# mLSTM stage of a hybrid attention and mLSTM block: output projected two steps behind the scores in place of three, numerators in two buffers, the turning at the end of the norm's step

## The chip, the core and the metric

The kernel runs on one core of one Trainium2 chip. The metric is the device time of one execution in microseconds (us), the median of several runs. The engines of the core are named as the profile names them: PE is TensorE (PEld its weight loads), ACT is ScalarE, DVE is VectorE, POOL is GpSimd, SP is SyncE, which issues the DMAs here. Each engine works through its own list of instructions in order; they meet at semaphores.

## What is computed

One layer of a streaming encoder for 2048 tokens of width 1024, all in float32. An input projection feeds stick-breaking attention (8 heads of 64) and an mLSTM (4 heads of 128); both results are normed per head, gated, joined, projected, normed and added to the residual; a gated embedding follows. The stage of this change holds the mLSTM, the norms and the output projection:

```python
for i in range(DEPTH):
    ...
    num = jnp.einsum('bhcls,bhcsv->bhclv', scores, v) + carry_scale[..., None] * jnp.einsum('bhcld,bhcvd->bhclv', q, c_prev)
    ...
    h = num / jnp.maximum(jnp.abs(den), jnp.exp(-m_t))[..., None]
    ...
    y_sb = _head_rmsnorm(_merge_heads(y_sb), sb_norm_w[i], SB_HEADS) * jax.nn.silu(sb_z)
    ...
    y_ml = jax.nn.sigmoid(ml_o) * _merge_heads(y_ml)
    y_ml = _head_rmsnorm(y_ml, ml_norm_w[i], ML_HEADS) * jax.nn.silu(ml_z)
    y = jnp.concatenate([y_sb, y_ml], axis=-1) @ w_out[i]
    h = h + _rmsnorm(y, post_norm_w[i])
```

## The kernel before

The program runs four stages one after the other: input projection, attention with the late part of the input projection, mLSTM with the output projection, layer embedding. The change touches the third, `mlstm_and_output_projection` (from L1364). Its work is cut into 16 chunks of 128 tokens. Each engine has a function `step(c, s)`, called for c from 0 to 18, where s is the parity of c; the first six calls and the last three are written out, the ten between are a loop of five turns with two steps each. A step holds parts of up to four chunks, told apart by lags: chunk c gets its scores, chunk c - 1 its norms (`NORM_LAG`), chunk c - 2 is turned (`TURN_LAG`), chunk c - 3 is projected, normed again, added to the residual and stored (`LAG`). The order of the calls in each `step` is the order of the engine's work; nothing else sorts it. `until` is a wait for a semaphore's count.

On TensorE, `score` (L1527) makes the scores and turned keys of two heads, `combine` (L1547) the three products of two heads with the state, the values and the weighted keys, `turn` (L1569) transposes one half of a chunk's normed rows into `turned`, a single PSUM bank of 512 columns, and `project` (L1578) makes one half of the output's columns with 24 matmuls: 8 pieces of the contraction, and for each the products low by high, high by low and high by high of a split into two float32r parts. `project` waits for both halves of the split, `yT_lo_done`.

On ScalarE, `weigh` and `carry` serve the scores, `high` (L1635) rounds the turned half to its high part, `squash` makes the sigmoids of the gates, `square` the squares for the norms, and `evacuate` (L1658) takes one half of the output out of PSUM (squares with their sum, then a copy). On VectorE, `low` (L1743) makes the low part and so frees `turned` (the next `turn` waits for it), `norm_heads` (L1760) scales the attention's rows and then gates the mLSTM's, `numerator` (L1776) adds the two parts of the numerators and updates the state, `divide` (L1791) divides and gates, `post` (L1812) applies the second norm. On GpSimd, `head_norms` (L1692) makes the inverse roots and the attention's gate product, `post_norm` the second norm's root, `add_residual` (L1720) adds x, `gate` (L1703) multiplies the gates. There is one buffer `num` for the numerators, so `numerator` of chunk c waits until the norm of chunk c - 1 has read it (`ml_gated`).

Of the kernel before, what the change touches and what calls it, by code (L numbers as in the profile page):

```python
# [5 lines left out]
P = 128  # L6
# [4 lines left out]
ACT = mybir.ActivationFunctionType  # L11
# [1352 lines left out]
def mlstm_and_output_projection(nc, ml, x, w_hi, w_lo, post_norm_w, ml_t, proj_n, y_rows,  # L1364
# [5 lines left out]
    with ExitStack() as ctx:  # L1370
# [33 lines left out]
        num = sb("c_num", [P, H, DV + 3])  # L1404
# [51 lines left out]
        NORM_LAG, TURN_LAG, LAG = 1, 2, 3  # L1456
        FIRST = 2 * LAG

        def steps(fori, step):
# [6 lines left out]
            for c in range(TOK, TOK + LAG):  # L1466
                step(c, c % 2)
# [16 lines left out]
        def _(sp):  # L1484
            def step(c, s):
# [16 lines left out]
                if has(c, LAG):  # L1502
# [3 lines left out]
                    if has(c, LAG + 1):  # L1506
                        store(d - 1, 1 - sd)
# [18 lines left out]
        def _(pe):  # L1526
# [60 lines left out]
            def step(c, s):  # L1587
# [3 lines left out]
                if has(c, TURN_LAG):  # L1591
                    turn(c - TURN_LAG, st, 0)
                if has(c, LAG):
                    project(c - LAG, sd, 0)
                if has(c, 0):
                    score(c, s, 1)
                    combine(c, s, 0)
                if has(c, TURN_LAG):
                    turn(c - TURN_LAG, st, 1)
                if has(c, LAG):  # L1600
                    project(c - LAG, sd, 1)
                if has(c, 0):
                    combine(c, s, 1)
# [4 lines left out]
        def _(act):  # L1608
# [39 lines left out]
            def square(b, s):  # L1648
# [6 lines left out]
                nc.scalar.activation(squares[:, SB_WIDTH:], num[:, :, 0:ML_DIM], ACT.Square, scale=ML_DIM ** -0.5)\  # L1655
# [11 lines left out]
            def step(c, s):  # L1667
# [3 lines left out]
                if has(c, TURN_LAG):  # L1671
                    high(c - TURN_LAG, st, 0)
# [4 lines left out]
                if has(c, 0):  # L1677
                    weigh(c, 1)
                    squash(c, s)
                    carry(c, 0)  # L1680
                if has(c, TURN_LAG):
                    high(c - TURN_LAG, st, 1)
                if has(c, LAG):
                    evacuate(c - LAG, sd, 1)
                if has(c, 0):
                    carry(c, 1)
# [4 lines left out]
        def _(pool):  # L1691
# [33 lines left out]
            def step(c, s):  # L1725
                if has(c, NORM_LAG):
                    head_norms(c - NORM_LAG, (s - NORM_LAG) % 2)
                if has(c, LAG):
                    post_norm(c - LAG)
                    add_residual(c - LAG, (s - LAG) % 2)  # L1730
# [6 lines left out]
        def _(dve):  # L1737
# [22 lines left out]
            def norm_heads(b, s):  # L1760
# [5 lines left out]
                                        ALU.mult).then_inc(scaled_done, 1)  # L1766
                until(dve, silu_done, b + 1)
                for h in range(H):
                    i = nc.vector.scalar_tensor_tensor(
                        out=y[s][:, SB_WIDTH + h * ML_DIM:SB_WIDTH + (h + 1) * ML_DIM], in0=num[:, h, 0:ML_DIM],  # L1770
# [5 lines left out]
            def numerator(c, p):  # L1776
# [3 lines left out]
                until(dve, ml_gated, c)  # L1780
# [341 lines left out]
```

## Time and profile before

| what | us |
|---|---|
| median of 3 runs (1872.56 to 1876.22) | 1875.04 |
| the profiled execution | 1874.27 |
| its span, from the first instruction to the last | 1872.5 |
| the mLSTM stage in it, from the first scores to the last matmul | 303.5 |

The stage runs from 1303.1 us to 1606.6 us of the span. Steps 0 to 3 begin at 1303.10, 1315.24, 1329.38 and 1345.06, step 4 at 1362.59; from there a step takes 17.0 us. The last scores are in step 15, which ends at 1566.67; steps 16 to 18 hold the tail. In the rows below, `L1574` is a line of the kernel before, `c_yT_lo<-c_turned,c_yT_hi` says what an instruction writes and reads, x4 how many like it were merged into the row, and a bracket gives the idle time of the engine ahead of it and what ended it. The granted TensorE clock (PEclk) is a share of the full 2.4 GHz; 0.50 is 1.2 GHz.

### The profile page before, as it was taken

The numbers are of one execution on the slowest core, as the hardware profiler recorded it, in microseconds if no ns is written. First come the engines' busy times: TensorE is split into PE (matmuls) and PEld (weight loads), VectorE is DVE, ScalarE is ACT, GpSimd is POOL, SyncE is SP. The second block draws the span as 40 slices with busy tenths as digits, with TensorE's granted clock in tenths as the row PEclk, the third lists the DMA queues.
The fourth block names the chain that finished last, engine by engine and source line by source line (L and its number), as shares of the span: only waits on it lengthen the run. The fifth ranks groups of instructions, "written<-read, shape, count | busy, mean of one in ns | idle before, by whom it ended". The sixth has DMA issues, their size and how long they took to land. (4 is left out here: it accounts for less than half of the span.)

```text
span 1872.5 us, 28255 instructions
## 1 busy us (share of the span) xinstructions
PE 1779.1 (95%) x8972; PEld 1448.8 (77%) x8972; DVE 1132.0 (60%) x1768; ACT 976.2 (52%) x2029; POOL 733.0 (39%) x972
## 2 busy tenths in 40 slices
PE   5999999999789999999999999996699999699998
PEld 4888888878478888888888888885588887588887
DVE  5531213455469888878897988785666655333333
ACT  4321212322267787878777878775667674311111
POOL 2100000000136767777777777775345555100000
PEclk9999999999999999999999999997799999899999
DMA  5657786121393647463746475532445453422221
GB/s 170 168 169 204 223 206 188 45 90 45 102 283 130 200 130 239 126 195 122 229 129 191 136 234 183 164 96 85 152 158 184 154 181 117 143 76 76 76 76 45
DMA packets 193386, 277.13 MB, mean 148 GB/s; under 512 B 66716, under 2 KB 128412, under 8 KB 184184
## 3 DMA queue, kind: packets, MB, share of 16 engines
q1 hardware_dynamic: 189592, 259.95, 45.6%
q0 software_dynamic: 3248, 12.62, 1.9%
q10 hardware_dynamic: 432, 3.15, 0.5%
q8 instruction: 59, 0.97, 0.2%
q14 instruction: 55, 0.45, 0.1%
HBM read 187.41 MB, written 88.26 MB: 147 GB/s over the span
## 5 line engine op out<-in xcount | busy, mean ns | idle before, releaser
L966 PE MATMUL b_late<-w_split,spare 128*128 128x512 f32 x1536 | 437.1, 412 | 1.0 <-ACT b_p_out L1048 0.6
L748 POOL TENSOR_TENSOR b_a_lo<-b_aT,b_a_hi 128x512 fp32r<-128x512 f32 (+1 forms) x320 | 367.6, 1149 | 25.6
L1120 DVE TENSOR_TENSOR_SCAN b_buf<-b_y,b_buf 128x511 f32<-128x511 f32 (+2 forms) x320 | 357.8, 1118 | 9.2
L966 PEld LDWEIGHTS b_late<-w_split,spare 128*128 128x128 f32 x1536 | 265.8, 190 | 43.4 <-issue 1.9
L746 POOL CAST b_a_hi<-b_aT 128x512 fp32r<-128x512 f32 (+1 forms) x320 | 182.4, 570 | 201.7 <-PE b_o L942 154.1
L1130 DVE SCALAR_TENSOR_TENSOR b_buf<-b_buf,b_y 128x512 f32<-128x512 f32 (+2 forms) x320 | 189.2, 591 | 113.8 <-PE b_y L928 111.6
L522 PE MATMUL a_po<-uT_hi,w_split 128*128 128x512 f32 x768 | 241.7, 396 | 2.1 <-DVE w_split L395 2.1
L1034 ACT ACTIVATE b_buf<-b_y 128x512 f32<-128x512 f32 (+2 forms) x320 | 171.4, 536 | 84.6 <-PE b_y L922 82.7
L1025 ACT ACTIVATE b_aT<-b_turned 128x512 f32<-128x512 f32 (+1 forms) x320 | 170.6, 533 | 75.0 <-POOL b_a_lo L748 71.7
L1036 ACT ACTIVATE b_buf<-b_buf 128x512 f32<-128x512 f32 (+2 forms) x320 | 181.9, 568 | 10.1
L904 PE MATMUL b_turned<-b_ident,b_buf 128*128 128x128 f32 x1088 | 172.3, 274 | 1.3 <-ACT b_aT L1025 1.3
L522 PEld LDWEIGHTS a_po<-uT_hi,w_split 128*128 128x128 f32 x768 | 145.4, 189 | 34.8 <-DVE w_split L395 2.5
L522 PE MATMUL a_po<-uT_lo,w_split 128*128 128x512 f32 x384 | 151.4, 394 | 0.0
L402 DVE SCALAR_TENSOR_TENSOR stage_lo<-a_po,stage_hi 128x512 fp32r<-128x512 f32 x48 | 33.2, 692 | 186.2 <-ACT stage_hi L317 186.2
L904 PEld LDWEIGHTS b_turned<-b_ident,b_buf 128*128 128x128 f32 x1088 | 126.6, 141 | 24.2 <-issue 2.9
L317 ACT ACTIVATE stage_hi<-a_po 128x512 fp32r<-128x512 f32 x48 | 28.7, 598 | 210.2 <-PE a_po L522 147.1
L193 POOL DMA_DIRECT2D w_raw<-in_w_in x5 | 4.5, 893 | 302.9 <-DVE w_split L395 302.8
L1971 PE MATMUL d_product<-w_split,d_hT_lo 128*128 128x512 f32 x256 | 103.7, 405 | 3.5 <-DVE spare L1279 3.3
L1583 PE MATMUL c_out<-w_split,c_yT_lo 128*128 128x512 f32 x256 | 104.1, 407 | 0.0
L1971 PE MATMUL d_product<-spare,d_hT_hi 128*128 128x512 f32 x256 | 101.9, 398 | 0.0
L1971 PE MATMUL d_product<-w_split,d_hT_hi 128*128 128x512 f32 x256 | 101.9, 398 | 0.0
L1583 PE MATMUL c_out<-spare,c_yT_hi 128*128 128x512 f32 x256 | 101.5, 396 | 0.0
(227 smaller groups left out, 3437.1 us busy)
## 6 DMA issues: line engine op xcount, KB each, us to landing
spare<-u_pair SPq DMA_DIRECT2D x61, 1024.0 KB, 5.3
proj_n<-b_p_out SPq DMA_DIRECT2D x64, 256.0 KB, 5.7
c_gates<-proj_n SPq DMA_DIRECT2D x16, 768.0 KB, 4.4
w_raw<-in_w_in POOLq DMA_DIRECT2D x5, 2048.0 KB, 10.5
x_in<-in_x SPq DMA_DIRECT2D x16, 512.0 KB, 4.3
qk_hi<-stage_hi SPq DMA_DIRECT2D x32, 256.0 KB, 2.6
qk_lo<-stage_lo SPq DMA_DIRECT2D x32, 256.0 KB, 3.2
u_pair<-uT_hi SPq DMA_DIRECT2D x16, 512.0 KB, 4.1
```

The costliest lines, as they stand in the source:

```text
L522: mm = pe.matmul(po[t][:], lhsT, rhs, start=(k == 0 and n == 0), stop=(k == KT - 1 and n == 2))
L746: nc.gpsimd.tensor_copy(hi[:, cols], raw).then_inc(hi_done, 1)
L748: nc.gpsimd.tensor_tensor(lo[:, cols], raw, hi[:, cols].bitcast(F32), ALU.subtract).then_inc(lo_done, 1)
L904: mm = pe.transpose(turned[slot % 2][:, r * P:(r + 1) * P], buf[(tile + r) % BUFS][:, key:key + P], ident[:])
L966: mm = pe.matmul(late[:], u_in[f % US][:, u_part, k, :], w[:, k, :], start=(i == 0), stop=(i == PASSES - 1))
L1025: nc.scalar.activation(aT[m % 2][:, cols], turned[slot_of_job[m] % 2][:, cols], ACT.Exp)\
L1034: nc.scalar.activation(b, y[u % YS][:, cols], ACT.Exp).then_inc(e_done, 1)
L1036: nc.scalar.activation(b, b, ACT.Ln, bias=1.0).then_inc(ln_done, 1)
L1120: nc.vector.tensor_tensor_scan(down, y[u % YS][:, 1:keys][:, ::-1], down, b[:, keys - 1:keys], ALU.add, ALU.subtract).then_inc(log_done, 1)
L1130: nc.vector.scalar_tensor_tensor(out=b, in0=b, scalar=LN_MAX, in1=y[u % YS][:, cols], op0=ALU.min, op1=ALU.max).then_inc(sp_done, 1)
L1583: mm = pe.matmul(out[n][:], yT[s][:, k, :], w[:, k, n * GROUP:(n + 1) * GROUP], start=(k == 0 and j == 0), stop=(k == KT - 1 and j == 2))
L1971: mm = pe.matmul(product[b][:], a[s][:, k, :], w[k][:, half], start=(k == ks[0] and i == 0), stop=(k == ks[-1] and i == 2))
```

## The change

The projection moves one step nearer: `TURN_LAG` from 2 to 1 and `LAG` from 3 to 2. What follows the projection (`post_norm`, `post`, `add_residual`, the store) keeps three steps under a new name, `POST_LAG`, and so runs one step after the projection. In a step of TensorE both turnings now stand behind the projection's second half, turn 0 ahead of `combine(c, 1)` and turn 1 behind it. On ScalarE and VectorE `high` and `low` follow in the same places. Turn 0 waits for the attention's rows alone, turn 1 for the mLSTM's. `num` becomes two buffers; VectorE's norm is cut in two, and the first numerator of chunk c stands between the parts. `post` moves from the end of VectorE's step to near its start. On GpSimd `post_norm` goes ahead of `head_norms` and `add_residual` stays behind it. The loop now begins at step 4.

```diff
-        num = sb("c_num", [P, H, DV + 3])
+        num = [sb(f"c_num{s}", [P, H, DV + 3]) for s in range(2)]
...
-        NORM_LAG, TURN_LAG, LAG = 1, 2, 3
-        FIRST = 2 * LAG
+        NORM_LAG, TURN_LAG, LAG, POST_LAG = 1, 1, 2, 3
+        FIRST = 4
...
                     until(sp, h_done, d - 1)
                     sp.dma_start(x_in[sd][:], x[tile(d), :]).then_inc(x_loaded[sd], 16)
-                    if has(c, LAG + 1):
-                        store(d - 1, 1 - sd)
+                if has(c, POST_LAG + 1):
+                    store(c - POST_LAG - 1, s)
...
             def turn(t, s, half):
-                until(pe, sb_y_done, t + 1)
-                until(pe, ml_gated, t + 1)
+                until(pe, (sb_y_done, ml_gated)[half], t + 1)
                 until(pe, yT_lo_done, 2 * t + half)
...
                 if has(c, 0):
                     score(c, s, 0)
-                if has(c, TURN_LAG):
-                    turn(c - TURN_LAG, st, 0)
                 if has(c, LAG):
                     project(c - LAG, sd, 0)
                 if has(c, 0):
                     score(c, s, 1)
                     combine(c, s, 0)
+                if has(c, LAG):
+                    project(c - LAG, sd, 1)
+                if has(c, TURN_LAG):
+                    turn(c - TURN_LAG, st, 0)
+                if has(c, 0):
+                    combine(c, s, 1)
                 if has(c, TURN_LAG):
                     turn(c - TURN_LAG, st, 1)
-                if has(c, LAG):
-                    project(c - LAG, sd, 1)
-                if has(c, 0):
-                    combine(c, s, 1)
...
             def step(c, s):
+                if has(c, POST_LAG):
+                    post_norm(c - POST_LAG)
                 if has(c, NORM_LAG):
                     head_norms(c - NORM_LAG, (s - NORM_LAG) % 2)
-                if has(c, LAG):
-                    post_norm(c - LAG)
-                    add_residual(c - LAG, (s - LAG) % 2)
+                if has(c, POST_LAG):
+                    add_residual(c - POST_LAG, (s - POST_LAG) % 2)
                 if has(c, 0):
                     gate(c, s)
...
-                until(dve, ml_gated, c)
-                nc.vector.tensor_tensor(num[:, 2 * p:2 * p + 2, 0:DV], carried[p][:, :, 0:DV], intra[:, :, 0:DV],
+                until(dve, ml_gated, c - 1)
+                nc.vector.tensor_tensor(num[s][:, 2 * p:2 * p + 2, 0:DV], carried[p][:, :, 0:DV], intra[:, :, 0:DV],
```

How it moves instructions shows on two engines, at the turn of one step of the loop to the next. TensorE before, from the last matmul of a projection's second half to the first of the next projection (`c_inter`, `c_intra` and `c_update` are `combine`, the rows from `c_scores` to `c_k_turned` are `score`, `c_turned` is `turn`):

```order
L1583 MATMUL c_out<-w_split,c_yT_hi 128x512
L1554 MATMUL c_inter<-c_state,v_or_qk 128x129 x2
...
L1560 MATMUL c_intra<-c_vx,c_wt 128x129 x2
L1565 MATMUL c_update<-c_vx,c_kw 128x129 x2
...
L1536 MATMUL c_scores<-v_or_qk 128x128 x2
L1537 MATMUL c_scores<-c_hidden,c_ident_b 128x256
...
L1544 MATMUL c_k_turned<-c_ident,v_or_qk 128x128 x2
...
L1574 MATMUL c_turned<-c_ident,c_y 128x128 x4
...
L1583 MATMUL c_out<-w_split,c_yT_lo 128x512
```

TensorE after, at the same place:

```order
L1582 MATMUL c_out<-w_split,c_yT_hi 128x512
...
L1573 MATMUL c_turned<-c_ident,c_y 128x128 x4
L1554 MATMUL c_inter<-c_state,v_or_qk 128x129 x2
...
L1560 MATMUL c_intra<-c_vx,c_wt 128x129 x2
L1565 MATMUL c_update<-c_vx,c_kw 128x129 x2
...
L1573 MATMUL c_turned<-c_ident,c_y 128x128 x4
...
L1536 MATMUL c_scores<-v_or_qk 128x128 x2
L1537 MATMUL c_scores<-c_hidden,c_ident_b 128x256
...
L1544 MATMUL c_k_turned<-c_ident,v_or_qk 128x128 x2
...
L1582 MATMUL c_out<-w_split,c_yT_lo 128x512
```

Both turnings (four transposes each) now stand between the second half of one projection and the next step's scores, with `combine` between them; before, one stood behind the first scores and one ahead of the projection's second half.

VectorE before, from the mLSTM's part of the norm (`c_y`) to the second norm (`c_h`), the second instruction of a pair and the sequencer's rows left out:

```order
L1769 SCALAR_TENSOR_TENSOR c_y<-c_num,c_rstd,c_gates 128x128 x4
L1781 TENSOR_TENSOR c_num<-c_carried,c_intra 128x2x129
...
L1745 TENSOR_TENSOR c_yT_lo<-c_turned,c_yT_hi 128x512
L1781 TENSOR_TENSOR c_num<-c_carried,c_intra 128x2x129
...
L1802 RECIPROCAL c_den<-c_den 128x4
...
L1806 SCALAR_TENSOR_TENSOR c_num<-c_num,c_den,c_gates 128x128 x4
...
L1817 SCALAR_TENSOR_TENSOR c_h<-c_h,c_post_rstd,c_post_w 128x1024
```

VectorE after, at the same place:

```order
L1783 TENSOR_TENSOR c_num<-c_carried,c_intra 128x2x129
...
L1771 SCALAR_TENSOR_TENSOR c_y<-c_num,c_rstd,c_gates 128x128 x4
L1745 TENSOR_TENSOR c_yT_lo<-c_turned,c_yT_hi 128x512
L1783 TENSOR_TENSOR c_num<-c_carried,c_intra 128x2x129
...
L1804 RECIPROCAL c_den<-c_den 128x4
...
L1808 SCALAR_TENSOR_TENSOR c_num<-c_num,c_den,c_gates 128x128 x4
L1745 TENSOR_TENSOR c_yT_lo<-c_turned,c_yT_hi 128x512
```

The second `low` of a step (`c_yT_lo`) now is the last instruction of the step, behind numerator, state, division and gating; before, the step's last `low` stood ahead of them.

ScalarE's step now ends with `evacuate` of the second half, `high` 0, `carry` 1, `high` 1; before, it ended with `high` 1, `evacuate` of the second half and `carry` 1, and `high` 0 stood behind the first `weigh`.

## Rows read from the trace of the kernel before

**Rows 1.** The page, busy time, share of the span and instructions of each engine.

```profile
PE 1779.1 (95%) x8972; PEld 1448.8 (77%) x8972; DVE 1132.0 (60%) x1768; ACT 976.2 (52%) x2029; POOL 733.0 (39%) x972
```

**Rows 2.** Windows: stretch, us, then busy us by engine, PEclk, DMA, GB/s.

```profile
1329.38:1345.06 15.68, 8.72 (x52) 7.19 (x51) 11.52 (x24) 9.68 (x20) 6.14 (x4) 0.72 0.37 116
...
1396.60:1413.61 17.01, 17.01 (x101) 14.20 (x100) 10.56 (x25) 11.72 (x28) 9.46 (x9) 1.00 0.54 168
...
1566.67:1606.50 39.83, 36.58 (x161) 29.45 (x160) 12.70 (x24) 9.69 (x24) 15.83 (x15) 0.96 0.26 93
```

**Rows 3.** Timeline of TensorE, steps 5 to 6: start us, us, engine, line.

```profile
1395.26 0.61 PE L1554 MATMUL c_inter<-c_state,v_or_qk 128*128 128x129 f32 x4
...
1396.60 0.61 PE L1536 MATMUL c_scores<-v_or_qk 128*128 128x128 f32 x4
...
1397.73 0.60 PE L1574 MATMUL c_turned<-c_ident,c_y 128*128 128x128 f32 x4
1398.09 0.48 PE L1583 MATMUL c_out<-w_split,c_yT_lo 128*128 128x512 f32 x1
...
1403.78 0.60 PE L1536 MATMUL c_scores<-v_or_qk 128*128 128x128 f32 x4
```

**Rows 4.** Timeline of ScalarE in the same stretch.

```profile
1395.46 0.60 ACT L1662 ACTIVATE c_junk<-c_out 128x512 f32<-128x512 f32 x1 [2.40 <-PE c_out L1583]
...
1396.51 0.64 ACT L1631 ACTIVATE c_carried<-c_inter,c_cols 128x129 f32<-128x129 f32 x2
```

**Rows 5.** Timeline of VectorE in the same stretch.

```profile
1397.19 0.42 DVE L1781 TENSOR_TENSOR c_num<-c_carried,c_intra 128x258 f32<-128x258 f32 x1 [1.36 <-ACT c_carried L1631]
...
1399.72 1.28 DVE L1817 SCALAR_TENSOR_TENSOR c_h<-c_h,c_post_rstd,c_post_w 128x1024 f32<-128x1024 f32 x1
...
1405.70 0.42 DVE L1740 SCALAR_TENSOR_TENSOR c_wt<-c_scores,c_wt 128x256 f32<-128x256 f32 x1 [2.59 <-ACT c_wt L1616]
```

**Rows 6.** Timeline of all engines around the last chunk's first turn.

```profile
1581.33 0.68 DVE L1745 TENSOR_TENSOR c_yT_lo<-c_turned,c_yT_hi 128x512 fp32r<-128x512 f32 x1
1581.93 1.27 DVE L1817 SCALAR_TENSOR_TENSOR c_h<-c_h,c_post_rstd,c_post_w 128x1024 f32<-128x1024 f32 x1
...
1582.16 1.09 PE L1574 MATMUL c_turned<-c_ident,c_y 128*128 128x128 f32 x4 [3.25 <-DVE c_yT_lo L1745]
...
1582.90 0.78 PE L1583 MATMUL c_out<-w_split,c_yT_lo 128*128 128x512 f32 x1
...
1583.28 0.59 ACT L1638 CAST c_yT_hi<-c_turned 128x512 fp32r<-128x512 f32 x1 [3.17 <-PE c_turned L1574]
...
1583.90 0.69 DVE L1745 TENSOR_TENSOR c_yT_lo<-c_turned,c_yT_hi 128x512 fp32r<-128x512 f32 x1 [0.70 <-ACT c_yT_hi L1638]
...
1589.58 0.60 PE L1574 MATMUL c_turned<-c_ident,c_y 128*128 128x128 f32 x4
```

**Rows 7.** Timeline of step 1, VectorE and GpSimd; then lines (xcount, busy, mean ns).

```profile
1321.99 0.69 DVE L1763 TENSOR_TENSOR c_y<-c_y_in,c_rstd 128x512 f32<-128x512 f32 x1 [1.58 <-POOL c_rstd L1697]
1322.60 4.23 DVE L1769 SCALAR_TENSOR_TENSOR c_y<-c_num,c_rstd,c_gates 128x128 f32<-128x128 f32 x4
1322.76 1.30 POOL L1700 TENSOR_TENSOR c_y<-c_y,c_gates 128x512 f32<-128x512 f32 x1 [0.81 <-DVE c_y L1763]
...
1324.04 2.39 POOL L1705 TENSOR_TENSOR c_gates<-c_gates,c_sigmoids 128x1024 f32<-128x1024 f32 x1
...
L1806 DVE SCALAR_TENSOR_TENSOR c_num<-c_num,c_den,c_gates 128x128 f32<-128x128 f32 x64 | 18.3, 348 | 0.6
...
L1723 POOL TENSOR_TENSOR c_h<-c_h,c_x 128x1024 f32<-128x1024 f32 x16 | 38.4, 2402 | 55.0 <-DVE c_h L1817 55.0
```

**Rows 8.** Windows (columns as in rows 2), then the idle time of TensorE between.

```profile
1315.44:1318.86 3.42, 1.92 (x15) 1.19 (x13) 3.27 (x12) 2.43 (x7) 0.00 (x0) 1.00 0.63 175
1318.86:1322.27 3.41, 3.41 (x17) 3.10 (x16) 1.13 (x3) 2.92 (x6) 2.52 (x2) 0.50 0.20 55
...
1318.15 0.71 PE L1536 MATMUL c_scores<-v_or_qk 128*128 128x128 f32 x4 [1.50 <-DVE c_wt L1740]
```

More of the change, by code:

```diff
@@ L1465, in steps @@
                     step(2 * n + (FIRST + s), s)
-            for c in range(TOK, TOK + LAG):
+            for c in range(TOK, TOK + POST_LAG):
                 step(c, c % 2)
@@ L1654, in square @@
                 until(act, ml_y_done, b + 1)
-                nc.scalar.activation(squares[:, SB_WIDTH:], num[:, :, 0:ML_DIM], ACT.Square, scale=ML_DIM ** -0.5)\
+                nc.scalar.activation(squares[:, SB_WIDTH:], num[s][:, :, 0:ML_DIM], ACT.Square, scale=ML_DIM ** -0.5)\
                     .then_inc(squares_done, 1)
@@ L1670, in step @@
                     weigh(c, 0)
-                if has(c, TURN_LAG):
-                    high(c - TURN_LAG, st, 0)
                 if has(c, NORM_LAG):
@@ L1680, in step @@
                     carry(c, 0)
+                if has(c, LAG):
+                    evacuate(c - LAG, sd, 1)
+                if has(c, TURN_LAG):
+                    high(c - TURN_LAG, st, 0)
+                if has(c, 0):
+                    carry(c, 1)
                 if has(c, TURN_LAG):
                     high(c - TURN_LAG, st, 1)
-                if has(c, LAG):
-                    evacuate(c - LAG, sd, 1)
-                if has(c, 0):
-                    carry(c, 1)
             steps(act.Fori, step)
@@ L1758, in mean_squares, with norm_attention @@
                         .then_inc(ss_done, 1)
-            def norm_heads(b, s):
+            def norm_attention(b, s):
                 until(dve, rstd_done, b + 1)
@@ L1766, in norm_heads, with norm_mlstm @@
                                         ALU.mult).then_inc(scaled_done, 1)
+            def norm_mlstm(b, s):
                 until(dve, silu_done, b + 1)
@@ L1774, in norm_heads, with numerator @@
                 i.then_inc(ml_gated, 1)
-            def numerator(c, p):
+            def numerator(c, s, p):
                 u = 2 * c + p
@@ L1793, in divide @@
                 until(dve, num_done, 2 * c + 2)
-                dens = num[:, :, ML_DIM]
+                dens = num[s][:, :, ML_DIM]
                 nc.vector.scalar_tensor_tensor(out=den[:, 0, :], in0=dens, scalar=-1.0, in1=dens,
@@ L1823, in step @@
                     weights_times_scores(c, 0)
-                if has(c, TURN_LAG):
-                    low(c - TURN_LAG, st, 0)
+                if has(c, POST_LAG):
+                    post(c - POST_LAG, (s - POST_LAG) % 2)
                 if has(c, NORM_LAG):
@@ L1830, in step @@
                 if has(c, NORM_LAG):
-                    norm_heads(c - NORM_LAG, (s - NORM_LAG) % 2)
+                    norm_attention(c - NORM_LAG, (s - NORM_LAG) % 2)
                 if has(c, 0):
-                    numerator(c, 0)
+                    numerator(c, s, 0)
+                if has(c, NORM_LAG):
+                    norm_mlstm(c - NORM_LAG, (s - NORM_LAG) % 2)
+                if has(c, TURN_LAG):
+                    low(c - TURN_LAG, st, 0)
+                if has(c, 0):
+                    numerator(c, s, 1)
+                    divide(c, s)
                 if has(c, TURN_LAG):
                     low(c - TURN_LAG, st, 1)
-                if has(c, 0):
-                    numerator(c, 1)
-                    divide(c, s)
-                if has(c, LAG):
-                    post(c - LAG, (s - LAG) % 2)
             steps(dve.Fori, step)
```

5 lines of the change are left out of this document (2 added, 3 removed).

## The prediction

> **What bounds the kernel now.** I read first the page: TensorE is busy for 95% of the span, so a stage can only shrink where it idles [rows 1]. The chain that ended last lies in the next stage, so it says nothing of this one. I then cut the mLSTM stage into its steps (one step is one chunk's scores). Steps 4 to 15 last 17.0 us each (one of the twelve stands in the rows), TensorE busy throughout at a granted clock of 1.00; step 2, still without a projection, lasts 15.68 us for 8.72 us of TensorE work; the tail after the last scores takes 39.83 us, nearly all of it the projections of the last three chunks [rows 2]. So before, the stage is bound by TensorE in the steady steps and by the chains of the other engines only at the start. The change can save in the two ends alone; in the middle it can at best keep 17.0 us.
>
> The pieces of a TensorE step, start to start [rows 3]: one `combine` 1396.60 - 1395.26 = 1.34 us, one `score` 1.13, one `turn` 0.36, one half of a projection 1403.78 - 1398.09 = 5.69.
>
> **What the change does to a steady step.** Before, the turning of a chunk and its projection lie a step apart, and the evacuation, both `high`, both `low` and the division run beside projections. After, the new order on TensorE is: projection's second half, turn 0, combine 1, turn 1, next score 0, next projection. That projection needs the very turns just made. Let z be the moment at which the second half has been issued, the 1395.26 of the rows.
>
> - ScalarE must evacuate that half before it may take turn 0: it starts 0.20 us after z and is free 1.05 us later, 1395.46 to 1396.51 [rows 4], so z+1.25. `high` 0 takes 0.59 [rows 6]: z+1.85. `low` 0 starts 0.03 later (1583.28 + 0.59 to 1583.90) and lasts 0.68 [rows 6]: z+2.56.
> - `turned` is one bank, so turn 1 waits for `low` 0. TensorE starts 0.15 us after a `low` ends (1581.33 + 0.68 to 1582.16 [rows 6]): z+2.7. Until then it has turn 0 and combine, 0.36 + 1.34 = 1.70. First new wait: **1.0 us**.
> - VectorE is in order, and `low` 1 now stands behind the second numerator, the state update and the division. It is free for the numerator 0.60 us after `low` 0 began (1581.33 to 1581.93 [rows 6]), z+2.5; from there to the end of the division it takes 1399.72 - 1397.19 = 2.53 us [rows 5], z+5.0; `low` 1 0.68 and the 0.15 of the restart: the projection may start at z+5.85. TensorE has turn 1 and score 0 from z+2.7, 0.36 + 1.13: z+4.19. Second new wait: **1.66 us**.
>
> So a step needs 17.01 + 2.66 = 19.67 us. Nothing in the program can fill these waits: TensorE is in order too, and the next scores already stand in them. This holds for the 13 steps 3 to 15: 13 x 2.66 = **+34.6 us**.
>
> **The start.** Steps 0 and 1 keep their work; step 1 gains the two turns and loses a wait of TensorE for a numerator; I take zero, bounds -2 and +1.5 (the largest wait of such a turn in the rows is 3.25 [rows 6], the least is none). Step 2 takes a whole projection: it becomes a steady step, 19.67 - 15.68 = **+4.0 us**.
>
> **The tail.** Two chunks' projections are left in place of three: 4 x 5.69 = 22.8, two turns 0.7. Waits: 2.8 before the first half (z+5.85 less the end of turn 1, z+3.06; no scores fill it), 2.7 - 0.36 = 2.35 before the last turn (no combine), and before the last projection a turn of about 0.6 from start to end (the 1.09 of the rows is at the lower clock [rows 6]), `high` 0.6, `low` 0.72, restart 0.15, less the 0.36 in which the turn is issued: 1.7. Sum 30.4, against 39.83: **-9.4 us**. The last chunk's norm, for which the turn at 1582.16 waited, now has a whole projection ahead of it as cover; without that the 3.25 us [rows 6] would be back. The post norm, the last residual and the last store follow the last half as before, so that cost cancels.
>
> **Edits at nothing.** Two numerator buffers let the next numerator pass the norm; where TensorE is busy throughout that buys nothing. `post` moves to the start of VectorE's step, into the 2.59 us that were idle ahead of 1405.70 [rows 5]; uncovered it would cost its 1.28 us. On SyncE the store goes a step later behind the load of x; it is due only when the same buffer is written again, half a step on, and if it were late ScalarE's evacuation would wait for it. The load of the gates still waits for the norm, which ends later in the step; the queue's loads for the next chunk stand behind it and still have most of a step.
>
> **The clock.** Every step now has two waits with little work between them. In the start before, the granted clock was 1.00 until 1318.86 and 0.50, the 1.2 GHz level, from there to 1322.27, after an idle time of 1.50 us [rows 8]; in the tail it fell after the 3.25 us, and the half projection from 1582.90 to 1589.58, its first matmul 0.78 us long in place of 0.48, took 6.68 in place of 5.69 [rows 3, 6]. So a fall costs 1.0 to 1.7 us; the latter is half of the time from 1318.86 to 1322.27, were all of it full of work. How often it falls the trace can't say: 0 to 15 times, steps 2 to 15 and the tail. The 1.50 us of the start are the row nearest to the new waits of 1.0 and 1.66, and the clock fell after them, though in thinner work; I take 10 falls at 1.4: **+14 us**. The Trainium skill (TensorE: Matmul & The Clock Gate, "A second HAM failure mode: psum-queue depth-cycling") says that small idle times between groups of matmuls make the clock swing between its levels; by it all 15 would fall, +21 us at 1.4, and the rows of the start agree.
>
> **Sum.** 34.6 + 4.0 - 9.4 + 14 = +43.2 on the profiled execution's 1874.27: **1917.5 us**. That execution lies 0.8 us under the median of 1875.04, which changes nothing here.
>
> **A second lock, on VectorE.** The mLSTM half of the norm reads two operands in SBUF. Such an instruction takes 0.348 us in the division, but four of them took 4.23 in step 1, beside GpSimd's 1.30 and 2.39 [rows 7]. The Trainium skill (SBUF — State Buffer, "Who interferes with whom") has this as a rule: with two inputs in SBUF VectorE shares a port with GpSimd, and the second to issue blocks until the first is done. The trace agrees. It speaks against this change, since `add_residual` no longer waits for a late `post`: the attention product, the residual and the gate now run on GpSimd without a break, 1.30 + 2.40 + 2.39 = 6.1 us, beside that norm. By the pieces above the attention norm can start about 8 us after a step's projection begins (5.69, then 1.92 from the scores at 1403.78 to VectorE's product at 1405.70 [rows 3, 5], then 0.42 for it) and takes 0.69 [rows 7], so GpSimd is done near 14.8 and the norm's last two instructions near 15.4; `low` 0 is due at 13.85 + 1.88 = 15.7. It just fits. Late by 0.3 us it costs 14 x 0.3 = 4 us, and late by 0.6 us 8.
>
> **The rivals.**
> 1. The clock stays at 1.00: 1874.27 + 29.2 = 1903.5. For it: the waits are shorter than all but one that preceded a fall. Chance 0.18.
> 2. The clock falls in every step at 1.7, and the norm comes 0.15 us late: 29.2 + 25.5 + 2 = +56.7, 1931. With 1.0 per fall and the norm 0.6 late it is 29.2 + 15 + 8 = 1926.5. Chance 0.16.
> 3. Faster: the waits don't exist, because the chain from evacuation to `low` 1 is done before TensorE arrives. It decides where that chain takes less than 3.19 us (turn, combine, turn, score) in place of 5.85. Then steps stay at 17.0, step 2 costs 17.0 - 15.7 = +1.3, the tail still saves 9.4: 1866.2. For it: VectorE and ScalarE are busy for only 62 and 69% of a steady step [rows 2]. Against it: every link is a row, and they are serial in three engines' order. Chance 0.04.
> 4. The waits are there but short. With w us of them per step the sum without the clock is 14 w + 1.3 less about 9.4, zero at w = 0.6. With half of mine, 1.33, it is +10.5: 1885. Chance 0.04, half of that within 0.2% of no change.
>
> **How the numbers follow.** The forecast has 0.58. The range reaches down over rival 1 by the start's -2, and up to rival 2: 1901 to 1931; about one in eight lies outside of it. A measurement of this kernel can tell some 0.2%, 3.7 us. Slower by more than that: the forecast, rivals 1 and 2 and half of 4, 0.94; within it 0.02; faster 0.04.
>
> **What the profile would show.** Right: steps of 19.5 to 21.5 us; in each, TensorE idle about 1.0 us before the second turn, ended by `low`, and 1.5 us or more before the projection, ended by `low` again; the stage's tail near 31 us; granted clock under 1.00 in the steps. Wrong: steps at 17.0 us; waits for the norm or for a load in their place; a clock of 1.00 throughout with steps over 19.7 (then a link of the chain was undersized); or a longer tail.

## The result, and the profile of the changed kernel

The changed kernel takes **1924.34 us** (median, 1921.19 to 1927.96), against 1874.55 us for the kernel before, run on the same chip: a ratio of 1.0265 with a 95% interval of 1.0249 to 1.028. It is slower, inside the range of 1901 to 1931 us, and 6.8 us above the predicted 1917.5. The profiled execution has a span of 1919.3 us and took 1921.19 us; the one before had 1872.5 and 1874.27.

The page first, TensorE to GpSimd, the counterpart of [rows 1]:

```profile
PE 1803.2 (94%) x8972; PEld 1461.5 (76%) x8972; DVE 1143.7 (60%) x1768; ACT 977.7 (51%) x2029; POOL 732.6 (38%) x972
```

The same instructions on every engine, and 47 us more span. TensorE is "busy" 24 us longer although it does the same work. Some 6 us of that are the ends of matmuls ahead of a wait, which the profile models: a steady step without a fall of the clock has 17.49 us of busy time in place of 17.01. The rest is slower matmuls, and what is left of the 47 us is idle time. Both show in the windows of the stage, the counterpart of [rows 2] and [rows 8] with the same columns: step 2; a steady step without a fall of the clock; one with a fall; the last scores and the tail; and the 3.41 us before and after a fall.

```profile
1330.12:1349.48 19.36, 18.58 (x100) 14.90 (x99) 8.40 (x23) 11.83 (x26) 7.13 (x7) 0.93 0.73 257
1369.00:1388.52 19.52, 17.49 (x100) 14.22 (x99) 11.57 (x26) 11.82 (x26) 9.43 (x8) 1.00 0.47 148
1388.52:1409.75 21.23, 18.95 (x100) 15.20 (x99) 11.83 (x27) 11.82 (x26) 9.43 (x8) 0.92 0.44 138
1597.05:1652.81 55.76, 47.45 (x204) 37.28 (x202) 23.98 (x46) 18.14 (x40) 18.98 (x16) 0.88 0.31 103
1387.45:1390.86 3.41, 1.79 (x13) 1.24 (x13) 3.20 (x12) 2.14 (x4) 0.01 (x1) 1.00 0.61 198
1390.86:1394.27 3.41, 2.95 (x7) 2.37 (x8) 3.01 (x5) 2.24 (x7) 0.00 (x0) 0.50 0.88 272
```

Steps took 17.01 us before; steps 3 and 4 take 19.52 each, steps 5 to 11 take 21.2 to 21.4 and 19.5 in turn, and the next three 22.25, 21.43 and 21.02; the longer ones are those with a fall of the clock. From 1390.86 to the end of the stage the clock falls to 0.50 (the 1.2 GHz level) ten times, eight times for 3.41 us and twice for 6.83, 41 us together. One more fall, from 1326.01 to 1332.84, lies across the start of step 2; the kernel before had such falls in its start too.

Now one turning between two projections, TensorE's timeline (columns as in [rows 3]; the number in brackets is the idle time ahead, and what ended it):

```profile
1365.81 0.60 PE L1573 MATMUL c_turned<-c_ident,c_y 128*128 128x128 f32 x4
...
1368.53 0.63 PE L1573 MATMUL c_turned<-c_ident,c_y 128*128 128x128 f32 x4 [0.78 <-DVE c_yT_lo L1745]
1369.00 0.61 PE L1536 MATMUL c_scores<-v_or_qk 128*128 128x128 f32 x4
...
1371.63 0.50 PE L1582 MATMUL c_out<-w_split,c_yT_lo 128*128 128x512 f32 x1 [1.34 <-DVE c_yT_lo L1745]
```

With z = 1365.81, where the projection's second half has been issued, the second turning starts at z+2.72 and the next projection at z+5.82. Both wait for the same producer. Its chain, ScalarE's timeline and then VectorE's with GpSimd's gate beside it, counterparts of [rows 4] and [rows 5]:

```profile
1366.01 0.60 ACT L1661 ACTIVATE c_junk<-c_out 128x512 f32<-128x512 f32 x1 [2.44 <-PE c_out L1582]
...
1367.06 0.60 ACT L1637 CAST c_yT_hi<-c_turned 128x512 fp32r<-128x512 f32 x1
1367.54 0.65 ACT L1630 ACTIVATE c_carried<-c_inter,c_cols 128x129 f32<-128x129 f32 x2
```

```profile
1364.38 2.39 POOL L1704 TENSOR_TENSOR c_gates<-c_gates,c_sigmoids 128x1024 f32<-128x1024 f32 x1
1364.46 3.25 DVE L1771 SCALAR_TENSOR_TENSOR c_y<-c_num,c_rstd,c_gates 128x128 f32<-128x128 f32 x4
1367.69 0.69 DVE L1745 TENSOR_TENSOR c_yT_lo<-c_turned,c_yT_hi 128x512 fp32r<-128x512 f32 x1
1368.30 0.41 DVE L1783 TENSOR_TENSOR c_num<-c_carried,c_intra 128x258 f32<-128x258 f32 x1
...
1369.76 1.14 DVE L1808 SCALAR_TENSOR_TENSOR c_num<-c_num,c_den,c_gates 128x128 f32<-128x128 f32 x4
1370.82 0.68 DVE L1745 TENSOR_TENSOR c_yT_lo<-c_turned,c_yT_hi 128x512 fp32r<-128x512 f32 x1
```

Evacuation, `high`, `low`, numerator, state update, division, `low` follow one another with next to nothing between them. VectorE's norm ends at 1364.46 + 3.25 = 1367.71, level with `high` (1367.06 + 0.60 = 1367.66), so `low` waits for two things at once. Over the whole run, the groups of TensorE's instructions by line (busy time, mean ns | idle time ahead and what ended it):

```profile
L1582 PE MATMUL c_out<-w_split,c_yT_lo 128*128 128x512 f32 x256 | 112.3, 439 | 21.5 <-DVE c_yT_lo L1745 21.5
L1573 PE MATMUL c_turned<-c_ident,c_y 128*128 128x128 f32 x128 | 20.3, 282 | 15.5 <-DVE c_yT_lo L1745 13.4 <-POOL c_y L1699 2.1
```

So the reading is: two waits in every step for the difference on VectorE, and a clock that they bring down. The experiments test each half of it. Theory A and the rivals named below each result are those of the expectation above it.

### The profile page after: what moved, and what is told of

It reads as the page before. It is cut to its first block and busy times, and to the rows that moved or that the text cites. A ratio compares the mean times of both kernels' runs of the same rounds, so it can differ in the third digit from the quotient of the medians.

```text
span 1919.3 us, 28331 instructions
## 1 busy us (share of the span) xinstructions
PE 1803.2 (94%) x8972; PEld 1461.5 (76%) x8972; DVE 1143.7 (60%) x1768; ACT 977.7 (51%) x2029; POOL 732.6 (38%) x972
## 5 line engine op out<-in xcount | busy, mean ns | idle before, releaser
L1582 PE MATMUL c_out<-w_split,c_yT_lo 128*128 128x512 f32 x256 | 112.3, 439 | 21.5 <-DVE c_yT_lo L1745 21.5
L1582 PE MATMUL c_out<-spare,c_yT_hi 128*128 128x512 f32 x256 | 108.0, 422 | 0.0
L1582 PE MATMUL c_out<-w_split,c_yT_hi 128*128 128x512 f32 x256 | 107.1, 418 | 0.0
```

Of the source, the lines that this page charges most:

```text
L1582: mm = pe.matmul(out[n][:], yT[s][:, k, :], w[:, k, n * GROUP:(n + 1) * GROUP], start=(k == 0 and j == 0), stop=(k == KT - 1 and j == 2))
```

## The experiments

Differences are against the changed kernel unless said otherwise. The stage is counted from its first matmul of the scores to the last one of the projection: 303.86 us before, 349.17 in the changed kernel. A step runs from the first scores of one chunk to those of the next.

### Is the second wait the chain's end? The projection waits for each half

```diff
-                until(pe, yT_lo_done, 2 * d + 2)
+                until(pe, yT_lo_done, 2 * d + 1)
                 until(pe, out_read, 2 * d - 1 + n)
                 for k in range(KT):
+                    if k == KT // 2:
+                        until(pe, yT_lo_done, 2 * d + 2)
```

> Changed kernel with one edit: the projection waits for the first half of the turned tile before its first matmul and for the second half only before its fifth k (half-way through its first output half). Theory A (the step is set by the chain from the end of the projection's issue through turning, ScalarE's copy, VectorE's difference, twice over, to the next projection): the second wait (1.34 us by the trace) goes, the first (0.8 us, ahead of the second turning) stays; steady step 18.0 to 18.2 us in place of 19.5; few clock falls are left; time 1876 to 1890 us. Rival B (the norm on VectorE and GpSimd is what comes late, so both halves are late): step stays at 19.3 or more, time 1915 us or more. Rival C (the first wait grows by what the second loses): step 19.0, time 1905 to 1915 us.

1882.72 us, ratio to before 1.0042 [1.0026, 1.0059]. Steps of 18.0 to 18.8 us for the most part. The groups by line:

```profile
L1584 PE MATMUL c_out<-w_split,c_yT_lo 128*128 128x512 f32 x256 | 105.0, 410 | 0.0
L1573 PE MATMUL c_turned<-c_ident,c_y 128*128 128x128 f32 x128 | 19.8, 277 | 20.8 <-DVE c_yT_lo L1747 18.8 <-POOL c_y L1701 2.0
```

The projection waits no more. Twelve of its matmuls now lie over the second half's chain. Theory A; 42 of the 50 us lost come back by this edit, the falls of the clock included, of which one is left after step 2. Rivals B and C are out as forecasts, but a part of B is there: the wait ahead of the second turning grew from 0.69 to 0.78 us a step to 1.07 in the mean of steps 3 to 15 (0.69 to 1.85). The timeline of one step (GpSimd, VectorE, ScalarE):

```profile
1455.92 2.39 POOL L1706 TENSOR_TENSOR c_gates<-c_gates,c_sigmoids 128x1024 f32<-128x1024 f32 x1
1455.99 3.25 DVE L1773 SCALAR_TENSOR_TENSOR c_y<-c_num,c_rstd,c_gates 128x128 f32<-128x128 f32 x4
...
1458.32 0.60 ACT L1639 CAST c_yT_hi<-c_turned 128x512 fp32r<-128x512 f32 x1
...
1459.17 0.68 DVE L1747 TENSOR_TENSOR c_yT_lo<-c_turned,c_yT_hi 128x512 fp32r<-128x512 f32 x1
```

`high` had ended at 1458.92, and `low` started at 1459.17, behind the norm. In the shorter step the norm beside GpSimd's gate is the later of the two.

### What stands inside the chain? The difference ahead of the division

```diff
                     numerator(c, s, 1)
-                    divide(c, s)
                 if has(c, TURN_LAG):
                     low(c - TURN_LAG, st, 1)
+                if has(c, 0):
+                    divide(c, s)
```

> Changed kernel with one edit: VectorE does the second half's difference (low) ahead of the division of the numerators in place of behind it. Theory A (the division, about 1.4 us of VectorE, stands inside the chain that ends at the projection): the wait ahead of the projection shrinks from 1.34 us to about 0.3, steady step 18.6 to 18.8 us at full clock, time 1888 to 1900 us. Rival B (the division is late in its place, and the norm of the next step, which needs the divided numerators, takes the gain back): time within 5 us of the changed kernel's 1924.

1889.38 us, ratio 1.0080 [1.0063, 1.0097]; steps of 18.3 and 18.7 us in turn.

```profile
L1582 PE MATMUL c_out<-w_split,c_yT_lo 128*128 128x512 f32 x256 | 105.2, 411 | 5.9 <-DVE c_yT_lo L1745 5.4
```

The wait ahead of the projection falls from 21.5 us to 5.9 in all: the division was in the chain, and nothing later misses it. Theory A.

### What costs, the early turning or the projection right behind it? Projection three steps back again

```diff
-        NORM_LAG, TURN_LAG, LAG, POST_LAG = 1, 1, 2, 3
-        FIRST = 4
+        NORM_LAG, TURN_LAG, LAG, POST_LAG = 1, 1, 3, 4
+        FIRST = 6
...
-                    store(c - POST_LAG - 1, s)
+                    store(c - POST_LAG - 1, 1 - s)
```

> Changed kernel with one part undone: the projection stands three steps behind the scores again (and what follows it four), while the turning stays at the end of the norm's step. Theory A (what costs is that a projection waits for a tile turned only at the end of the step before it): the wait ahead of the projection is gone, the 0.8 to 1.0 us ahead of the second turning stays; steady step 17.8 to 18.1 us, tail 8 us longer than in the changed kernel; time 1884 to 1900 us. Rival B (the turning right behind its norm is the cost by itself, through VectorE's order and the port that GpSimd shares with it): step 19.0 or more, time 1915 us or more. Rival C (turning early costs nothing): 1872 to 1880 us.

1887.26 us, ratio 1.0067 [1.0051, 1.0084]; steps of 18.0 to 18.9 us.

```profile
L1582 PE MATMUL c_out<-w_split,c_yT_lo 128*128 128x512 f32 x256 | 103.8, 406 | 0.0
L1573 PE MATMUL c_turned<-c_ident,c_y 128*128 128x128 f32 x128 | 21.2, 291 | 21.5 <-DVE c_yT_lo L1745 17.0 <-POOL c_y L1699 4.5
```

Theory A again, from the other side, with steps longer than the 17.8 to 18.1 us expected: without the close projection the second wait is gone, and the first, which comes from turning both halves a `combine` apart, remains, at 0.78 to 1.6 us a step. It is longer than in the changed kernel where the norm ends behind `high` again, by up to 0.95 us.

### How much of it is the clock? The waits filled with work nobody reads

```diff
+            def keep_busy(count):
+                for _ in range(count):
+                    pe.matmul(out[0][:], w_hi[:, 0, 0:P], w_lo[:, 0, 0:GROUP], start=True, stop=True)
+
             def project(d, s, n):
+                until(pe, out_read, 2 * d - 1 + n)
+                if n == 0:
+                    keep_busy(5)
                 until(pe, yT_lo_done, 2 * d + 2)
-                until(pe, out_read, 2 * d - 1 + n)
...
                     combine(c, s, 1)
+                if has(c, LAG):
+                    until(pe, out_read, 2 * (c - LAG) + 1)
+                    keep_busy(3)
```

> Changed kernel with matmuls added that nobody reads: five of 128x512 into the projection's first output bank ahead of the projection's wait for the turned tile, three ahead of the second turning (once the bank has been read). The waits on VectorE stay, but TensorE works through them. Theory A (the 11 falls of the granted clock are a cost of their own, 1.9 us each by the steps with and without one): clock 1.00 nearly all through the stage, at most 2 falls, every step 19.5 to 19.8 us, time 1902 to 1910 us. Rival B (what is slow at the lower clock would have waited anyway): steps 19.5 to 21.4 as before or all about 20.5, time 1918 us or more.

1902.97 us, ratio 1.0154 [1.0137, 1.0171]: 21.4 us faster than the changed kernel, with 128 matmuls of 128x512 more. Two neighbouring steps and the tail after the last step, windows with the columns of [rows 2], and the added matmuls by line:

```profile
1388.55:1408.37 19.82, 19.48 (x108) 15.41 (x107) 11.85 (x27) 11.81 (x26) 9.43 (x8) 1.00 0.47 146
1408.37:1427.79 19.42, 19.42 (x108) 15.57 (x108) 11.42 (x26) 11.82 (x26) 9.44 (x8) 1.00 0.48 147
1604.15:1635.24 31.09, 28.07 (x124) 21.65 (x122) 12.53 (x21) 6.95 (x17) 9.56 (x8) 1.00 0.25 89
```

```profile
L1579 PE MATMUL c_out<-spare,w_split 128*128 128x512 f32 x128 | 37.8, 417 | 0.0
```

The clock stays at 1.00 from the end of the start to the end of the stage, and the steps, 19.4 and 19.8 us in turn, are about as long as the changed kernel's 19.5 without a fall. So from step 3 on this kernel is the changed one at full clock, and it separates the two terms of the prediction: 28.4 us of chain (1902.97 less 1874.55), the rest clock. In the two profiled executions the stage lasts 332.48 against 349.17 us, 16.7 less. The filling itself costs 1.0 us in step 2 (20.37 against 19.36), where the changed kernel has no wait ahead of the projection; from step 3 on, where all ten falls lie, it is 285.64 against 303.33 us. So the ten falls cost 17.7 us, **1.77 us each**. Theory A.

### Does each wait cost its own length? The first half's copy ahead of the evacuation

```diff
-                if has(c, LAG):
-                    evacuate(c - LAG, sd, 1)
                 if has(c, TURN_LAG):
                     high(c - TURN_LAG, st, 0)
+                if has(c, LAG):
+                    evacuate(c - LAG, sd, 1)
```

> Changed kernel with one edit: ScalarE copies the first turned half (high) ahead of evacuating the projection's second output half, in place of behind it (squaring 0.6 us and copying 0.7 us stand ahead of it now). Theory A (the step is set by the chain that runs back from the next projection; the second half's difference on VectorE waits there for the division, which waits for the second numerator, which waits for the second carry that is queued behind the same evacuation on ScalarE): the wait ahead of the second turning shrinks, but the projection starts no sooner; steady step 19.4 to 19.8 us at full clock, time 1917 to 1930 us. Rival B (each wait costs its own length): the wait ahead of the second turning, 0.8 us in each of 14 steps, is gained, with some of the falls of the clock; time 1895 to 1912 us.

1938.15 us, ratio 1.0344 [1.0327, 1.0362]: 14 us slower than the changed kernel, and outside of both expectations. The first wait hardly shrank (0.60 to 0.71 us in place of 0.69 to 0.78), and the chain to the projection had grown: its wait is 1.7 to 2.3 us. ScalarE and then VectorE in one step, whose z is 1455.82:

```profile
1456.53 0.59 ACT L1637 CAST c_yT_hi<-c_turned 128x512 fp32r<-128x512 f32 x1 [2.96 <-PE c_turned L1573]
1457.01 0.60 ACT L1661 ACTIVATE c_junk<-c_out 128x512 f32<-128x512 f32 x1
...
1458.06 0.65 ACT L1630 ACTIVATE c_carried<-c_inter,c_cols 128x129 f32<-128x129 f32 x2
```

```profile
1454.46 3.24 DVE L1771 SCALAR_TENSOR_TENSOR c_y<-c_num,c_rstd,c_gates 128x128 f32<-128x128 f32 x4
1457.63 0.68 DVE L1745 TENSOR_TENSOR c_yT_lo<-c_turned,c_yT_hi 128x512 fp32r<-128x512 f32 x1
1458.74 0.43 DVE L1783 TENSOR_TENSOR c_num<-c_carried,c_intra 128x258 f32<-128x258 f32 x1 [0.44 <-ACT c_carried L1630]
```

`high` is 0.54 us earlier after z than in the changed kernel, yet `low` is no earlier (z+1.81 against z+1.88), since VectorE is in its norm until then (1454.46 + 3.24 = 1457.70). The evacuation is put off, the carry behind it too, and the numerator starts at z+2.92 in place of z+2.49. The clock now fell in every step from 3 on, and once in the tail (14 falls, 72 us at 0.50). How much is chain and how much clock, the next kernel tells: the same order, with seven and two matmuls as filling.

> The kernel with the first half's copy moved ahead of the evacuation (1938.2 us, 78 us of its stage at clock 0.50) with unread matmuls added in the waits, seven of 128x512 ahead of the projection's wait and two ahead of the second turning, so that the clock stays up. It tells how much of that kernel's 14 us over the changed kernel is a longer chain and how much the clock. Theory A (the second carry, now queued behind an evacuation that starts 0.6 us later, makes numerator, division and the second difference later, by the trace some 0.5 us from the end of the projection's issue to the next projection): every step 19.9 to 20.2 us, time 1907 to 1914 us, over the 1903 us of the changed kernel with the same filling. Rival B (only the clock, the chain being no longer): steps 19.3 to 19.6 us, time 1898 to 1904 us.

1908.49 us, ratio 1.0178 [1.0163, 1.0194]. Two neighbouring steps:

```profile
1389.70:1410.02 20.32, 19.73 (x109) 15.60 (x108) 11.80 (x27) 11.83 (x26) 9.43 (x9) 1.00 0.48 145
1410.02:1429.82 19.80, 19.66 (x107) 15.76 (x108) 11.38 (x26) 11.83 (x26) 9.40 (x8) 1.00 0.46 143
```

Theory A: steps 0.4 to 0.5 us longer than in the filled changed kernel, 5.5 us in all; the other 8 of the 14 us are clock. What I had left out of my expectation was the instruction that queues behind the one that I moved.

### Is GpSimd's port behind it? The residual ahead of the norm of the heads

```diff
+                if has(c, POST_LAG):
+                    add_residual(c - POST_LAG, (s - POST_LAG) % 2)
                 if has(c, NORM_LAG):
                     head_norms(c - NORM_LAG, (s - NORM_LAG) % 2)
-                if has(c, POST_LAG):
-                    add_residual(c - POST_LAG, (s - POST_LAG) % 2)
```

> Changed kernel with one edit: GpSimd adds the residual (2.4 us) ahead of the norm of the heads, so that its gate and not its addition stands beside VectorE's norm. Theory A (the norm on VectorE ends level with the copy that low waits for, so that shortening it gives a few tenths at most): step 19.3 to 19.7 us at full clock, time 1910 to 1925 us. Rival B (GpSimd beside VectorE is what makes the norm, and so the turning, late): step 18.7 or less, time under 1905 us.

1920.31 us, ratio 1.0242 [1.0225, 1.0259], which overlaps with the changed kernel's. VectorE's timeline:

```profile
1384.67 1.49 DVE L1771 SCALAR_TENSOR_TENSOR c_y<-c_num,c_rstd,c_gates 128x128 f32<-128x128 f32 x4
1387.91 0.69 DVE L1745 TENSOR_TENSOR c_yT_lo<-c_turned,c_yT_hi 128x512 fp32r<-128x512 f32 x1 [1.75 <-ACT c_yT_hi L1637]
```

The norm takes 1.49 us in place of 3.25 and VectorE then stands idle for 1.75 us: it waits for `high`. Steps without a fall last 19.5 us (one 19.9) as before. Theory A: in the changed kernel the norm and `high` were level, so an earlier norm alone gains nothing, as an earlier `high` alone gained nothing. Both together were not run.

### Can the gain of the ends be kept? The second turning behind the next scores

If TensorE turns the second half only after the next step's first scores, those scores lie over the first half's chain, and with the halves above the projection lies over the second's.

```diff
                     score(c, s, 0)
+                if has(c, TURN_LAG + 1):
+                    turn(c - TURN_LAG - 1, 1 - st, 1)
                 if has(c, LAG):
                     project(c - LAG, sd, 0)
...
                     combine(c, s, 1)
-                if has(c, TURN_LAG):
-                    turn(c - TURN_LAG, st, 1)
```

> Changed kernel with two edits: the projection waits for each half of the turned tile by itself, and TensorE turns the second half behind the next step's first scores in place of at the end of its own step. Theory A (with the first wait off the end of a step, about 1.9 us of scores lie over the first half's copy and difference, and 12 matmuls of the projection over the second's): waits ahead of turning and projection under 0.3 us each, steady step 17.1 to 17.6 us, few clock falls, tail some 8 us shorter than before's; time 1862 to 1875 us. Rival B (VectorE or ScalarE is by now what sets the step, since low and high stand at the end of their queues and hold up the next step's weights): step 18.0 or more, time 1880 us or more.

1880.52 us, ratio 1.0033 [1.0021, 1.0046]: rival B by its numbers, at the edge. Steps 3 and 4 take 17.02 us, those after 18.2 to 18.6. One of the latter: TensorE, VectorE, GpSimd.

```profile
1474.34 0.55 PE L1573 MATMUL c_turned<-c_ident,c_y 128*128 128x128 f32 x3 [1.02 <-DVE c_yT_lo L1747]
```

```profile
1470.46 3.22 DVE L1773 SCALAR_TENSOR_TENSOR c_y<-c_num,c_rstd,c_gates 128x128 f32<-128x128 f32 x4
1473.60 0.68 DVE L1747 TENSOR_TENSOR c_yT_lo<-c_turned,c_yT_hi 128x512 fp32r<-128x512 f32 x1
```

```profile
1470.39 2.36 POOL L1706 TENSOR_TENSOR c_gates<-c_gates,c_sigmoids 128x1024 f32<-128x1024 f32 x1
```

`high` had ended at 1471.49 + 0.60 = 1472.09, but `low` started at 1473.60, right behind a norm of 3.22 us that began 0.07 us after GpSimd's gate. So VectorE sets the step, as rival B had it, but by its norm and not by holding up the next step's weights. What decided nothing by itself in the changed kernel decides here. So the two edits together with the residual moved ahead:

> As the kernel with late second turning and halves, and GpSimd adds the residual ahead of the norm of the heads. Theory A: TensorE is the bound again, step 16.9 to 17.2 us, time 1858 to 1868 us, faster than both. Rival B (the norm gets later by the addition, and the next step's numerators with it): step 17.5 or more, time 1875 us or more.

**1862.27 us, ratio 0.9936 [0.9919, 0.9952]**: faster than both, than the kernel before by 0.6%. VectorE and GpSimd in the same place, then windows of a steady step and of the tail after the last step:

```profile
1478.19 1.55 DVE L1773 SCALAR_TENSOR_TENSOR c_y<-c_num,c_rstd,c_gates 128x128 f32<-128x128 f32 x4
1480.36 0.69 DVE L1747 TENSOR_TENSOR c_yT_lo<-c_turned,c_yT_hi 128x512 fp32r<-128x512 f32 x1 [0.62 <-ACT c_yT_hi L1639]
```

```profile
1476.41 2.39 POOL L1706 TENSOR_TENSOR c_gates<-c_gates,c_sigmoids 128x1024 f32<-128x1024 f32 x1
```

```profile
1446.22:1463.24 17.02, 17.02 (x100) 14.17 (x99) 10.39 (x25) 11.93 (x28) 9.57 (x9) 1.00 0.55 169
1565.36:1594.05 28.69, 25.79 (x110) 20.27 (x108) 11.43 (x23) 6.92 (x17) 9.93 (x9) 0.94 0.28 92
```

The gate starts 1.78 us ahead of the norm, so only the end of it stands in the norm's way; `low` now waits for `high`. Every step from 3 on lasts 17.02 us, as before the change, and the tail 28.69 in place of 40.29 (before, from the end of the last step with scores, 1566.67, to the end of the last matmul of the projection, 1606.96). Those 11.6 us are nearly the whole gain of 12.

Is the late turning needed for that? The other two edits alone:

> Changed kernel with halves and the residual ahead of the norm of the heads, but the second turning left at the end of its own step. It tells whether the move of the second turning is needed for the 1862 us of the kernel with all three. Theory A (ScalarE's evacuation and the first half's copy and difference take 2.7 us from the end of the projection's issue to the second turning, and TensorE has 1.8 us of work there): a wait of 0.8 us a step is left, steps 17.8 to 18.0 us, time 1872 to 1880 us. Rival B (the norm beside GpSimd's gate was the whole of that wait): steps 17.0 to 17.2, time 1860 to 1866 us.

1878.46 us, ratio 1.0017 [1.0008, 1.0026], steps of 18.0 to 18.2 us, just above those expected: theory A, the late turning is worth 16 us of it. The wait ahead of the second turning is back at 0.69 to 0.78 us in each of the steps 2 to 15, where the kernel with halves alone had 1.07 in the mean. So the norm was what lengthened it there, and moving the residual is worth the 4.3 us between the two medians.

### Do the two numerator buffers do anything by themselves? On the kernel before

```diff
-        num = sb("c_num", [P, H, DV + 3])
+        num = [sb(f"c_num{s}", [P, H, DV + 3]) for s in range(2)]
...
-                until(dve, ml_gated, c)
+                until(dve, ml_gated, c - 1)
```

> Kernel before with the numerators in two buffers (and the wait for the norm one tile looser) and nothing else. Theory A (VectorE works in the order of its queue, and the norm stands ahead of the next numerator there in any case): no change, 1872 to 1878 us, step 17.01 us. Rival B (the buffers are a gain that the change's other parts hide): under 1870 us.

1874.61 us against 1874.62 for the kernel before beside it, ratio 1.0000 [0.9991, 1.0009]; steps of 17.03 us. Theory A.

## Why the prediction was right, and where it was off

By its own steps:

- **The two waits.** Forecast: second turning at z+2.7, projection at z+5.85. Measured: z+2.72 and z+5.82. The idle times that the profile shows, 0.69 to 0.78 and 1.17 to 1.51 us, are some 0.25 us shorter than the 1.0 and 1.66 forecast, because it counts them from the modelled end of the matmuls before, and I from start to start. The length of a step is what counts: 19.67 forecast, 19.4 to 19.8 at full clock. In the filled kernel steps 3 to 14 last 235.1 us together against 204.6 before: +30.5 for twelve steps, where the forecast makes 12 x 2.66 = 31.9. The two kernels that take away the second wait and the one that shortens the chain show that the waits, and not something beside them, cost this.
- **Step 2**: +4.0 forecast, 19.36 - 15.67 = +3.7. That is near in part by luck: step 2 has only the first wait, 0.78 us, and none ahead of its projection; instead its first 2.7 us ran at the lower clock. **Steps 0 and 1**: zero forecast, 26.48 against 26.28 us, +0.2.
- **The tail**: 30.4 us and -9.4 forecast; 31.09 at full clock, from the filled kernel, and -9.2. In the changed kernel itself two falls lie in it.
- **The sum without the clock**: +29.2 forecast, +28.4 measured by the filled kernel, of which its filling adds 1.0 in step 2. By the terms it is 0.2 + 3.7 + 30.5 + 2.4 (step 15, 19.43 less 17.01) - 9.2 = 27.6.
- **The clock** is the step that missed, as the term of the sum that was mis-sized. "I take 10 falls at 1.4: +14 us": there were ten falls, but they cost 17.7 us of the profiled stage, 1.77 each, above the 1.0 to 1.7 from which I had chosen. I had priced a fall of 3.41 us, and two of the ten lasted 6.83; per 3.41 us at 0.50 it is 17.7 / 12 = 1.47 us, so the price per stretch of 3.41 us held, and the time that I gave the lower clock was too short. That there were just ten is luck: I had said that the trace can't tell the count.
- **The miss of 6.8 us** splits so. The profiled execution, at 1921.19, lies 3.7 us above the forecast: +3.7 by the clock, -1.6 by the chain and the ends (27.6 against 29.2), +1.6 outside the stage. The other 3.2 us are the distance to the median of the four executions, of which the profiled one is the fastest. The mean granted clocks of the four were 0.968 (1921.19 us), 0.970 (1921.93), 0.965 (1926.75) and 0.966 (1927.96): the two long ones had the lower clock, which fits more time at 0.50 in them. Where in the span it lay no run shows, so this part stays open.
- The Trainium skill (TensorE: Matmul & The Clock Gate, "A second HAM failure mode: psum-queue depth-cycling") had the clock swing with small idle times between groups of matmuls, which I counted as 15 falls. The trace agrees in kind, with 10 in the changed kernel; 14 came only with the longer second wait of 1.7 to 2.3 us, and with a single wait of 0.7 to 1.9 us in a step (halves; halves and residual) there was at most one after step 2.
- **The edits at nothing** held: the numerator buffers by their own run, `post` and the queues by the absence of any other releaser ahead of turnings and projections in the groups by line, but for 2.1 us for GpSimd's `c_y` in step 1. One was slightly off: I let what follows the last half cancel, and the next stage's first turning came 12.09 us after the last projection in place of 11.09. In the other kernels of this study it lies between 10.8 and 12.1 with no order, so I take it for a transfer's variation and not for the change.
- **The lock on VectorE.** Forecast: the norm just fits, 0.3 us ahead of the `low` that follows it. Measured: level with `high` within 0.05 us. The Trainium skill's rule (SBUF — State Buffer, "Who interferes with whom") held in each trace: with the gate issued 0.07 to 0.08 us ahead of it the norm took 3.2 us, with the gate issued 1.85 us ahead 1.5. In the changed kernel moving the gate gained nothing that stands out of the interval; with the halves it gained 4.3 us (1882.72 against 1878.46), and with the late turning 18 (1880.52 against 1862.27).
- **The rivals.** Rival 1, the clock at 1.00 and 1903.5 us, is what the filled kernel is, at 1902.97. Rival 2's two parts came half: a price per fall near its 1.7, but not in every step, and a norm that was level and not late. Rivals 3 and 4 needed a chain shorter than it is; rival 3's 1866.2 us (steps at 17.0, the tail's gain kept) is where the kernel with three edits went, by taking the chain off TensorE's path.

## What to carry to other kernels

Fewer steps between producer and consumer save work at the two ends of a pipeline once, and cost in each step whatever of the chain between them no longer lies under other work: here 9 us against 2.5 us times thirteen. Lay the chain out from the moment its first link may start, over all engines and in their order, and compare it with what the consumer has to do in that time; then look for work of the consumer that can stand between, as the scores and half a projection did. A wait on TensorE is paid twice where it brings the clock down, and an engine order that is free in one version (the gate beside the norm) is the bound in the next.

## What the runs showed of the hardware that was not expected

- Moving a copy on ScalarE 0.5 us earlier made the kernel 14 us slower, 8 of them through the clock: 72 us of the stage at 0.50 in place of 41.
- Time at 0.50 cost less than half of itself: 17.7 us for 41, and 29.5 us for 72 (320.83 less 291.35, from step 3 to the end of the stage in the kernel with the early copy, bare and filled). A part of it was waiting anyway: in the low stretch shown above TensorE was busy for 2.95 of 3.41 us.
- Eight unread matmuls of 128x512 in a step, put into its waits, made the kernel 21 us faster, with no other change to its work.
- Four instructions of VectorE took 3.25, 2.45, 1.82, 1.54 and 1.49 us where GpSimd's product of 2.39 us had begun 0.08, 0.88, 1.52, 1.79 and 1.85 us before them (steps of the changed kernel and of those with the residual moved ahead): each time what was left of the product, and 0.94 to 0.95 us more.
